# Making the queries of three head pairs inside the attention instead of ahead of it, and ordering the first phase by other durations

## The edit

In the first phase only the queries of head pair 0 are made (two heads, `qh` 0 and 1, instead of eight). The normalized query latent (QN) is stored to HBM (qn_spill) instead of the other queries. In the attention, for each of the 24 chunks of head pairs 1 to 3, the latent and the rotary table rows are loaded again, and two new fillers ("q", m, 0) and ("q", m, 1) make the chunk's two query heads with the rest of the query weight (WQ2, which is loaded early in the attention); VectorE multiplies them by the table (TABL) straight into the query buffer (QR), of which there are now 3 instead of 4. In the scheduler of the first phase the durations in WORK are replaced, STEP goes from 57 to 52, and the second and third dependent ScalarE instructions of a task (Ln, then Exp) become tasks of their own, with the lag of 0.25 us between them, so that others may be put between them. The y tile loses one of its four pair slots (`home`).

The scheduler:

```diff
-    ("P", "kvss"): 0.22, ("P", "qss"): 0.44, ("P", "qh"): 0.44, ("P", "sc"): 0.22, ("P", "pv"): 0.44, ("P", "eb"): 0.6, ("P", "b"): 0.22,
-    ("A", "sq"): 1.05, ("A", "rs"): 1.45, ("A", "kv"): 0.62, ("A", "ql"): 0.62, ("A", "kvss"): 1.45, ("A", "qss"): 1.45, ("A", "qs"): 0.62,
-    ("A", "gate"): 2.2, ("A", "sc"): 0.6, ("A", "yr"): 1.5, ("A", "eb"): 1.0, ("A", "sins"): 2.8, ("A", "late"): 7.0,
-    ("V", "h"): 1.0, ("V", "kr"): 2.2, ("V", "ks"): 0.72, ("V", "vs"): 0.72, ("V", "kvn"): 0.76, ("V", "qn"): 1.5, ("V", "qh"): 0.72,
-    ("V", "sg"): 0.72, ("V", "rsum"): 1.45, ("V", "y"): 0.6, ("V", "ind"): 4.5, ("V", "ebr"): 0.7, ("V", "b"): 1.4, ("V", "rope"): 4.6,
-    ("G", "sc"): 1.45, ("G", "yq"): 1.4, ("G", "vp1"): 4.0, ("G", "ebm"): 5.4,
-    ("S", "x"): 0.4, ("S", "q"): 0.4, ("S", "late"): 2.6, ("S", "tabx"): 0.9, ("S", "tabo"): 0.9, ("S", "kr"): 0.8, ("S", "g"): 0.4, ("S", "posi"): 1.3, ("S", "qr"): 1.7,
+    ("P", "kvss"): 0.216, ("P", "qss"): 0.432, ("P", "qh"): 0.432, ("P", "sc"): 0.31, ("P", "pv"): 0.432, ("P", "eb"): 0.6, ("P", "b"): 0.216,
+    ("A", "sq"): 0.946, ("A", "rs"): 0.56, ("A", "rsx"): 0.536, ("A", "kv"): 0.477, ("A", "ql"): 0.477, ("A", "kvss"): 0.56, ("A", "kvssx"): 0.536,
+    ("A", "qss"): 0.56, ("A", "qssx"): 0.536, ("A", "qs"): 0.477, ("A", "gate"): 0.477, ("A", "gateln"): 0.62, ("A", "gatex"): 0.536,
+    ("A", "sc"): 0.477, ("A", "yr"): 0.536, ("A", "yrx"): 0.536, ("A", "eb"): 1.0, ("A", "sins"): 2.8, ("A", "late"): 7.0,
+    ("V", "h"): 0.66, ("V", "kr"): 2.3, ("V", "ks"): 0.6, ("V", "vs"): 0.71, ("V", "kvn"): 0.66, ("V", "qn"): 1.33, ("V", "qh"): 0.6,
+    ("V", "sg"): 0.6, ("V", "rsum"): 1.43, ("V", "y"): 0.34, ("V", "ind"): 4.5, ("V", "ebr"): 0.7, ("V", "b"): 1.4, ("V", "rope"): 4.6,
+    ("G", "sc"): 1.23, ("G", "yq"): 1.22, ("G", "vp1"): 4.0, ("G", "ebm"): 5.4,
+    ("S", "x"): 0.4, ("S", "q"): 0.4, ("S", "late"): 2.6, ("S", "tabx"): 0.9, ("S", "tabo"): 0.9, ("S", "kr"): 0.8, ("S", "g"): 0.4, ("S", "posi"): 1.3, ("S", "qr"): 1.3, ("S", "qn"): 0.4,
 }
-WAY = {"x": 10.5, "q": 6.0, "late": 6.0, "tabx": 4.0, "tabo": 5.0, "kr": 4.0, "g": 7.0, "posi": 8.0, "qr": 10.0}
+WAY = {"x": 10.5, "q": 6.0, "late": 6.0, "tabx": 4.0, "tabo": 5.0, "kr": 4.0, "g": 7.0, "posi": 8.0, "qr": 10.0, "qn": 6.0}
...
-    STEP = 57.0
+    STEP = 52.0
     tasks, frees = {}, {}
+    stepped = set()
...
+
+    def second(entry, step):
+        return ("A", (entry[0] + step,) + entry[1:])
+
+    def add_second(entry, step, due, before=None):
+
+        first = ("A", entry) if before is None else before
+        add("A", (entry[0] + step,) + entry[1:], due, [first])
+        stepped.add((second(entry, step), first))
...
+            add_second(("rs", n), "x", at(w + 0.13))
...
             base += [("qs", j, u) for u in range(4)] + [("ql", j, 0), ("ql", j, 1), ("qss", j)]
         else:
             base = [("kv", a), ("ks", a), ("kvss", a), ("ql", j, 0), ("ql", j, 1), ("vs", a), ("qss", j), ("kv", o), ("kr", j), ("ks", o), ("kvss", o), ("qs", j, 0)]
-            for h in range(8):
-                base += [("qh", j, h)] + ([("vs", o)] if h == 1 else []) + ([("qs", j, h // 2)] if h in (3, 5, 7) else [])
+            base += [("qh", j, 0), ("vs", o), ("qh", j, 1)] + [("qs", j, u) for u in (1, 2, 3)]
...
-                    add("V", ("kvn", n), at(f) + 4, [("A", ("kvss", n)), late if n >= 4 else None])
+                    add("V", ("kvn", n), at(f) + 4, [("A", ("kvssx", n)), late if n >= 4 else None])
...
                 prev = latents[latents.index(("P", b)) - 1][1] if latents.index(("P", b)) else None if ("P", b) in latents else None
                 add("A", b, at(f) + 1, [("P", b)] + ([("V", ("kvn" if prev[0] == "kvss" else "qn", prev[1]))] if prev else []))
+                add_second(b, "x", at(f) + 1)
                 frees[b] = ("A", b)
...
-                    add("V", ("qn", j), at(f) + 5, [("A", ("qss", j)), ("P", ("qh", j - 1, 7)) if j else None])
+                    add("V", ("qn", j), at(f) + 5, [("A", ("qssx", j)), ("P", ("qh", j - 2, 1)) if j >= 2 else None, ("S", ("qn", j - 2)) if j >= 2 else None])
+                    add("S", ("qn", j), at(f) + 7, [("V", ("qn", j))])
...
             elif k == "qh":
                 h = b[2]
-                m = 4 * j + h // 2
                 add("P", b, at(f), [("V", ("qn", j)), D("wq"), ("P", ("qh", j, h - 1)) if h else None])
-                add("V", b, at(f) + 1, [("P", b), ("S", ("q", m - 3)) if m >= 3 else None, ("S", ("tabo", j)) if j else D("tab0")])
+                add("V", b, at(f) + 1, [("P", b), ("S", ("q", j - 3)) if j >= 3 else None, ("S", ("tabo", j)) if j else D("tab0")])
                 frees[b] = ("V", b)
                 if h % 2:
                     dead = [("P", en) for en in (("ks", o), ("kr", j), ("vs", o), ("ss", o), ("ql", j, 1))] if final and h == 1 else []
-                    add("S", ("q", m), at(f) + 2, [("V", b)] + dead)
+                    add("S", ("q", j), at(f) + 2, [("V", b)] + dead)
                 if h == 0 and j:
-                    add("S", ("tabo", j), at(f) - 10, [late if j >= 2 else None, ("V", ("qh", j - 1, 7))])
+                    add("S", ("tabo", j), at(f) - 10, [late if j >= 2 else None, ("V", ("qh", j - 1, 1))])
...
             add("P", g, at(f), [("V", ("h", 2 * g[1], 7)), D("w3g"), ("P", gate_no(c - 1)) if c else ("P", ("eb", 13))])
-            add("A", g, at(f) + 2, [("P", g), ("V", ("sg",) + gate_no(c - 2)[1:]) if c >= 2 else None, ("A", gate_no(c - 1)) if c else None])
-            add("V", ("sg",) + g[1:], at(f) + 4, [("A", g), ("S", ("g", g[1] - 2, g[2] // 4)) if g[1] >= 2 else None])
+            add("A", g, at(f) + 2, [("P", g), ("V", ("sg",) + gate_no(c - 2)[1:]) if c >= 2 else None, second(gate_no(c - 1), "ln") if c else None])
+            add_second(g, "ln", at(f) + 2)
+            add_second(g, "x", at(f) + 2, second(g, "ln"))
+            add("V", ("sg",) + g[1:], at(f) + 4, [second(g, "x"), ("S", ("g", g[1] - 2, g[2] // 4)) if g[1] >= 2 else None])
...
                 frees[en] = ("V", ("rsum", jc, i, g))
                 if g:
                     prev = ((pr - 1) // 4, (pr - 1) % 4) if pr else None
-                    add("A", ("yr", jc, i), at(f) + 7, [("V", ("rsum", jc, i, 1)), ("A", ("yr",) + prev) if pr else None])
-                    add("G", ("yq", jc, i), at(f) + 9, [("A", ("yr", jc, i)), ("V", ("y",) + prev) if pr else None])
+                    add("A", ("yr", jc, i), at(f) + 7, [("V", ("rsum", jc, i, 1)), ("A", ("yrx",) + prev) if pr else None])
+                    add_second(("yr", jc, i), "x", at(f) + 7)
+                    add("G", ("yq", jc, i), at(f) + 9, [("A", ("yrx", jc, i)), ("V", ("y",) + prev) if pr else None])
...
             work, due, after, t = tasks[k]
             if any(d not in done for d in after):
                 return None
-            ready[k] = max([t] + [done[d] + (lag if d[0] != k[0] else 0.0) for d in after])
+            ready[k] = max([t] + [done[d] + (lag if d[0] != k[0] or (k, d) in stepped else 0.0) for d in after])
```

The kernel:

```diff
-    q_dram = nc.dram_tensor("q_spill", [NSL, 128, 8, 512], BF16, kind="Internal").ap()
+    q_dram = nc.dram_tensor("q_spill", [NSL, 128, 2, 512], BF16, kind="Internal").ap()
+    qn_dram = nc.dram_tensor("qn_spill", [NSL, 128, 2, 512], BF16, kind="Internal").ap()
...
-        WQ = ca.get("wq", [128, 2, 1024], BF16)
+        WQ = ca.get("wq", [128, 2, 256], BF16)
         QST = [ca.get("qst%d" % i, [128, 2, 512], BF16) for i in range(3)]
+        QN = [ca.get("qn1", [128, 2, 512], BF16)]
         RS2 = ca.get("rs2", [128, 512], F32)
+        ca.p += 1024
...
-        QR = [pa.get("qr%d" % i, [128, 2, 512], BF16) for i in range(4)]
+        QR = [pa.get("qr%d" % i, [128, 2, 512], BF16) for i in range(3)]
+        QL = [pa.get("ql0", [128, 2, 512], BF16)]
...
-        YT = pb.get("yt", [128, 4, TO], BF16)
+        YT = pb.get("yt", [128, 3, TO], BF16)
+        WQ2 = pb.get("wq2", [128, 2, 768], BF16)
+        TABL = pb.get("tabl", [128, 512], F32)
+        QL += [pb.get("ql1", [128, 2, 512], BF16)]
...
+        home = (2, 0, 1, 2)
         slots = [(p, j, hh, s) for p, j in chunks for s in range(4 * j + 3) for hh in range(2)]
         sidx = {sl: k for k, sl in enumerate(slots)}
...
+        q_first = 0
+        for m in range(NSL, 4 * NSL):
+            begin = [sidx[chunks[m - n] + (0, 0)] for n in (2, 0)]
+            q_first = max(begin[0] + 2, q_first + 14)
+            for h in range(2):
+                assert q_first < begin[1] - 9
+                keys.append((("q", m, h), q_first, begin[1] - 9 + h))
...
-        for part, (lo, hi, more) in enumerate(((0, cut, 5 * n_os + len(keys) - 16), (cut, NS - 20, 3 * (len(split) - n_os) + 16))):
+        for part, (lo, hi, more) in enumerate(((0, cut, 5 * n_os + len(keys) - 16 + 8 * NSL), (cut, NS - 20, 3 * (len(split) - n_os) + 16 + 24))):
...
                     reader = max(reader, now + 1300.0) + (1400.0 if en[0] == "kn" else 700.0)
+                    if en[0] == "q":
```

(147 more changed lines are left out.)

38 lines of the change are left out of this document (22 added, 16 removed).

## The computation

```python
def mla_group(q_lat, kv_lat, k_rope, positions, q_a_norm, w_q_b, kv_a_norm, w_kv_b):
    B, S, _ = q_lat.shape
    q = (rmsnorm(q_lat, q_a_norm) @ w_q_b).reshape(B, S, MLA_HEADS, MLA_NOPE + MLA_ROPE)
    q_nope, q_pe = q[..., :MLA_NOPE], rope(q[..., MLA_NOPE:], positions)
    kv = (rmsnorm(kv_lat, kv_a_norm) @ w_kv_b).reshape(B, S, MLA_HEADS, MLA_NOPE + MLA_V)
    k_nope, v = kv[..., :MLA_NOPE], kv[..., MLA_NOPE:]
    k_pe = rope(k_rope, positions)
    ...   # causal: p = softmax((q_nope . k_nope + q_pe . k_pe) * (64 + 32) ** -0.5), o = p @ v, 8 heads of 64

def swa_group(q, k, v, positions, rel_bias, sinks):
    ...   # 8 query heads, 2 key heads of 64, window of 128 in blocks of 128, bias by distance, sinks

def reference(x, positions, norm_gain, w_in, q_a_norm, w_q_b, kv_a_norm, w_kv_b,
              sinks, rel_bias, w_out, final_norm):
    ...
        h = rmsnorm(x, norm_gain[layer])
        proj = h @ w_in[layer]
        q_lat, kv_lat, k_rope, q_s, k_s, v_s, gate = jnp.split(proj, offs, axis=-1)   # 256, 128, 32, 512, 128, 128, 1024
        o_a = mla_group(q_lat, kv_lat, k_rope, positions, ...)
        o_b = swa_group(q_s, k_s, v_s, positions, rel_bias, sinks[layer])
        y = jnp.concatenate([o_a, o_b], axis=-1) * jax.nn.silu(gate)
        x = x + y @ w_out[layer]
    return rmsnorm(x, final_norm)
```

## Where the time went without the edit

| What | Value |
|---|---|
| time, median of 3 runs (lowest to highest) | 1607.37 us (1599.32 to 1607.78) |
| span of the profiled execution, slowest core | 1603.7 us |
| spans of the 8 cores | 1591.8 to 1603.7 us |
| TensorE matmul busy | 1468.5 us (92%) |
| ScalarE busy | 1385.9 us (86%) |
| VectorE busy | 884.8 us (55%) |
| GpSimd busy | 316.4 us (20%) |
| chain that ended last, by engine | TensorE 74%, VectorE 9%, issue 7%, ScalarE 6%, DMA 2% |
| HBM read, written | 106.86 MB, 52.95 MB |

### Its profile

One profiled execution on the slowest core, in us unless ns is written; L12 is line 12 of the kernel. 1 busy time (PEld: TensorE's weight loads), 2 busy tenths in 40 slices (PEclk: granted clock), 3 DMA queues, 4 the chain that ended last, 5 costly groups with the idle time before them and its releaser, 6 DMA issues.

```text
span 1603.7 us, 56014 instructions; the slowest of 8 cores (1591.8 to 1603.7 us)
## 1 busy us (share of the span) xinstructions
PE 1468.5 (92%) x22931; PEld 738.9 (46%) x22978; DVE 884.8 (55%) x1184; ACT 1385.9 (86%) x1946; POOL 316.4 (20%) x295
## 2 busy tenths in 40 slices
PE   3889999999996899999999999999999999998993
PEld 1334444444432454455555444455544454454541
DVE  6868878877967552213554122464222356566657
ACT  3588888787774899999999999999999988898992
POOL 1224454445565110000110000011000010000000
PEclk9999999999997999999999999999999999999997
DMA  7963345335215311221122222211222031334444
GB/s 184 209 202 100 111 142 155 94 91 157 71 47 124 99 42 48 92 70 62 50 55 65 74 78 62 64 43 42 78 87 78 29 88 32 130 126 155 138 155 158
DMA packets 43961, 155.95 MB, mean 97 GB/s; under 512 B 5568, under 2 KB 7232, under 8 KB 41408
## 3 DMA queue, kind: packets, MB, share of 16 engines
q1 hardware_dynamic: 41696, 144.90, 28.7%
q0 software_dynamic: 2016, 7.47, 3.1%
HBM read 106.86 MB, written 52.95 MB: 100 GB/s over the span
## 4 chain that ended last, share of the span: by engine, by line
PE 74%; DVE 9%; issue 7%; ACT 6%; DMA 2%; POOL 1%; DVEq 0%; SPq 0%; POOLq 0%; ACTq 0%
PE psx L1128 26%; PE psx L974 13%; PE psx L1154 12%; PE psx L1170 6%; PE psx L1107 5%; ACT pt L1302 5%; PE psx L1024 2%; PE psx L1035 2%; DVE rc L1563 1%; PE psx L987 1%; PE psx L1045 1%; PE psx L1004 1%; PE psx L1091 1%; PE psx L1085 1%; DVE ob L1525 1%
## 5 line engine op out<-in xcount | busy, mean ns | idle before, releaser
L1302 ACT ACTIVATE pt<-psx 128x512 bf16<-128x512 f32 (+2 forms) x1306 | 1001.7, 898 | 54.2 <-PE psx L1128 50.3
L1128 PE MATMUL psx<-qr,kt 128*32 128x512 bf16 (+3 forms) x9216 | 744.4, 365 | 17.8 <-ACT pt L1302 9.9
L1128 PEld LDWEIGHTS psx<-qr,kt 128*32 128x32 bf16 x9216 | 300.7, 95 | 345.4 <-issue 239.2
L1154 PE MATMUL psx<-pt,vp 128*32 128x512 bf16 (+3 forms) x4608 | 340.0, 362 | 5.1 <-issue 3.5
L1509 DVE TENSOR_TENSOR rr<-psx,xo 128x512 f32<-128x512 f32 x128 | 88.0, 690 | 371.8 <-PE psx L1107 370.7
L1170 PE MATMUL psx<-pt,vp 128*32 128x512 bf16 (+3 forms) x2304 | 226.8, 363 | 2.1 <-issue 2.1
L1668 POOL TENSOR_TENSOR ps<-px,eb 128x512 bf16<-128x512 f32 x128 | 169.6, 1344 | 178.2 <-ACT px L1271 153.2
L1693 POOL COPY swp<-rc 64x512 f32<-64x512 f32 x31 | 19.5, 628 | 910.2 <-DVE rc L1548 910.2
L1107 PE MATMUL psx<-wo,g 128*32 128x512 bf16 x1792 | 156.2, 383 | 14.3 <-DVE g L1536 6.7
L1154 PEld LDWEIGHTS psx<-pt,vp 128*32 128x32 bf16 x4608 | 137.3, 96 | 65.0 <-issue 9.5
L974 PE MATMUL psx<-ho,w3g 128*128 128x512 bf16 x499 | 119.4, 383 | 5.6 <-DVE qst L1435 3.9
(11 more groups left out here) (140 smaller groups left out, 1599.1 us busy)
## 6 DMA issues: line engine op xcount, KB each, us to landing
xt<-xt SPq DMA_DIRECT2D x15, 2048.0 KB, 10.6
xo<-x_own SPq DMA_DIRECT2D x32, 512.0 KB, 4.3
r_spill<-rr SPq DMA_DIRECT2D x32, 512.0 KB, 3.1
xo<-r_spill SPq DMA_DIRECT2D x32, 512.0 KB, 4.3
out<-ob SPq DMA_DIRECT2D x32, 512.0 KB, 2.9
q_spill<-qst SPq DMA_DIRECT2D x32, 256.0 KB, 4.2
g_spill<-sg SPq DMA_DIRECT2D x16, 512.0 KB, 3.9
qr<-q_spill SPq DMA_DIRECT2D x32, 256.0 KB, 3.5
```

The costliest lines, as they stand in the source:

```text
L1128: m = e.matmul(PSX[rows, o:o + 512 - c0], lhsT=KT[hh][:, k0:k0 + 32], rhs=QR[m_ % 4][:, hh, c0:512], start=True, stop=not (diag and t == 0))
L1154: m = e.matmul(bank(VB)[32 * c:32 * c + 32, c0:512], lhsT=VP[:, kbs[t], 2 * hh, 32 * half:32 * half + 32], rhs=PT[(2 * d + hh) % 5][:, t, ...
L1302: m = e.activation(out=PT[k % 5][:, part, 0:w], in_=src, func=AF.Exp)
```

## Forecast, written ahead of the run

The prediction took TensorE to bound the first phase, and TensorE and ScalarE to be both nearly full in the attention. About 28 us gained less 13 us lost made 15 us under 1607, so 1592 us, range 1574 to 1610 us.

## Timing with the edit

New time over old: 1.0094, so slower.

The kernel got slower: 1615.62 us against 1605.69 us, each the median of 5 runs, 9.9 us or 0.6% more; the ratio over all runs counted is 1.0094, 95% interval 1.0058 to 1.0131. Four of the five runs of the changed kernel lie between 1615.35 and 1615.78 us, the fifth took 1634.69 us and lifts the ratio. Executions over 1.5% above the fastest of their kernel, in which cores of one die had a lower granted clock, are left out of all medians here. The forecast was 1592 us, faster, with a range of 1574 to 1610 us.

A forecast was written before the change was run, and what follows sets the result against it.

The forecast's parts named there:

- TensorE bounds the first phase, and all 20.7 us of the removed matmuls lie on the path: First phase: TensorE, busy 57.42 of 60 us in a steady stretch, is the limit; removing 96 matmuls saves 20.7 us.
- 2.5 us extra at the end of the phase, where the matmuls ran at a low clock: Last step of the first phase: its eight matmuls took 3.53 us at granted clock 0.80, so 2.5 us more saved.
- 2 us from the smaller weight load: Start-up stretch of the first phase, DMA busy 0.77: the query weight's load shrinks, saving 2 us.
- 3 us from the new order: Steady steps of the first phase: the new order recovers 3 us of TensorE's about 15 us of remaining idle time.
- The 20.7 us come back in the attention and cost 13 us: Attention, TensorE and ScalarE both nearly full: the added fillers partly fit into idle time and lengthen it by 13 us.
- 28 less 13: Whole kernel: first phase about 28 us shorter, attention 13 us longer, so 15 us shorter than 1607.
- The adverse case: Whole kernel: 23 us gained, 33 us lost in the attention, about 1617 us; slower by over 0.5% had chance 0.12.

## Review

### Why the prediction was wrong

The change moved the time the other way than forecast: 9.9 us slower by the medians (ratio 1.0094), where 15 us, about 0.9%, were expected to be won.

**The main cause.** The queries moved into the attention are made there by small matmul groups between the slots (query fillers). In three places such a filler stood 2 slots behind that of the chunk before. It needs the query latent and a table loaded from HBM, and there is one table, so its load could be issued only after VectorE had used the table for the chunk before; the latent's load is issued behind it. TensorE takes its instructions in a fixed order and stood for 10.6 us in all on the slowest core (10.3 to 12.9 us on the eight cores), once 4.70 us in a row, and ran at the lower of its two clock levels after that longest wait. With nothing changed but the fillers' places, the query fillers of two chunks at least 11 slots apart and most others shifted with them, these waits were gone, the attention went from 1084.4 to 1068.8 us and the kernel from 1615.6 to 1601.5 us, which is 0.17% under the kernel before (ratio 0.9983, interval 0.9968 to 0.9998). So the waits decided the sign. Of the 15.6 us, 13.7 us were gained in two of the three chunks that waited, the chunks j = 3 (the queries of the fourth 1024 positions) of head pairs 3 and 4, counted from 1. Without the waits the change gains some 3 us, not 15, because the first phase gave 17.5 us and not 28.

This is how one such place reads, the query filler in the chunk j = 3 of pair 3 on the slowest core (start us, us, instruction, wait before it):

```profile
1081.53 1.04 PE L1156 MATMUL psx<-ql,wq 128*32 128x512 bf16 x8 [4.70 <-DMA ql<-qn_spill]
```

After the wait, matmul groups that take 0.43 us from start to start take 0.85 us for some 4 us, and the stretch from 1078 to 1090 us has a granted clock of 0.72:

```profile
1078.00:1090.00 12.00, 8.43 (x108) 3.61 (x108) 1.38 (x2) 4.93 (x7) 0.00 (x0) 0.72 0.24 72
```

ScalarE is busy 4.93 of these 12 us. The cost is more than the wait: the chunk with this place grew by 7.8 us (28.4 to 36.2 us) where the wait was 4.70 us. From 1081.53 to 1086.83 us TensorE did six and a half groups in 5.30 us that take 2.8 us at 0.43 us each, so an estimate for the clock is 2.5 us; four more filler units in this chunk are 0.9 us. Not every such wait was followed by the lower level: in the chunk j = 3 of pair 2, TensorE waited 2.84 us until 814.50 us and went on at the full clock, the third value from the end here (1.00):

```profile
814.50:821.00 6.50, 6.41 (x113) 3.02 (x117) 2.76 (x4) 5.22 (x7) 0.00 (x0) 1.00 0.22 62
```

The Trainium skill, TensorE: Matmul & The Clock Gate, section "What's actually happening", says that the default of the clock is the throttled state and that activity releases it. The trace agrees at this place: the half-rate groups are the first ones after the wait of 4.70 us, and the full rate came back at 1086.83 us with the matmuls going on. The Trainium skill, PSUM — Partial Sum Buffer, section "Engine vs sequencer instructions", says that matmuls start and complete in program order. The trace agrees: the scores for ScalarE, which need nothing of that latent, came out only behind the filler that waited until 1081.53 us.

**Step by step.**

- *TensorE bounds the first phase, and all 20.7 us of the removed matmuls lie on the path.* Half right. In the steady steps it held: with the queries alone moved, the distance from the norm of tile 6 to that of tile 15 shrank by 11.2 us over four and a half steps, 2.5 us a step against the 2.6 us removed. Over the first steps nothing came: tile 3 was normalized at 88.4 us instead of 88.7 us, and tile 6 at 192.5 us instead of 192.4 us. Between 60 and 90 us DMA was busy all the time (1.01 before, 1.00 with the queries alone moved), with TensorE at 20 of 30 us in both. I had seen TensorE at 48.89 of 60 us from 60 to 120 us and still counted these steps at full price. Why nothing was gained from tile 3 to tile 6 either, where DMA was no longer full, I didn't settle.
- *2.5 us extra at the end of the phase, where the matmuls ran at a low clock.* Wrong. The last query multiplication came 25.0 us sooner, but the attention started only 17.5 us sooner. With the queries alone moved, the last window attention output came at 492.5 us instead of 508.0 us, as much sooner as the first exponential (15.5 us). So the end of the phase follows the window attention, not the queries.
- *2 us from the smaller weight load.* Not seen: the norm of input tile 2 came at 82.4 us instead of 74.1 us. With the queries alone moved its squares started at 58.7 us instead of 59.8 us, but its norm came at 75.7 us, so nothing was left of it.
- *3 us from the new order.* The net was 2.0 us, close by luck, as the sum of two larger terms that I had not forecast. The shorter durations made the list scheduler issue the load of input tile 3 ahead of that of tile 2. Tile 2 is needed first, and its squares started at 66.7 us instead of 59.8 us. With only these two loads put back, the attention started 4.8 us sooner. The rest of the new order was worth 6.8 us, more than I had allowed.
- *The 20.7 us come back in the attention and cost 13 us.* This is the step that failed and decided the sign: the attention got 26.8 us longer. The sum had no term for waits for the moved work's own loads, and 15.6 us went when the fillers were spaced. The size of the work itself is less certain. With half of the added matmuls taken out (10.4 us; the queries then lack half of the latent) the attention got 5.0 us shorter and the kernel 2.4 us. Doubled, the 5.0 us give an estimate of 10 us for all of it, not far from the 13, but attentions with one and the same plan measured 1084.4, 1084.7 and 1087.5 us. Nor are the 11.2 us that remained after the spacing all work: 4.7 us of them lie in the chunk j = 3 of pair 2, where TensorE then waited 2.7 us for VectorE's gate product, and 2.5 us in the chunk j = 3 of the first pair. There the plan has only 2 filler units (0.4 us) more, but a piece of the output projection now stands close behind its gate product, and TensorE waits 1.9 us for it, on all eight cores and in every kernel with the queries moved; before, no such wait lay in that chunk. This is its row in the changed kernel, from 545 to 560 us; no run took it away alone.

```profile
PE psx L1178 <- DVE ga L1666: 1.9, 1, 1.9
```

- *No term for the tail.* It grew by 4.0 us. Query fillers took places of the output projection in the last pair, so that by the kernel's plan the last chunk holds 57 units of it instead of 49. With the spacing it holds 60 and the tail was 37.9 us, against 36.4 us in the changed kernel and 32.4 us before. VectorE came late to the last accumulator, behind its backlog of finished output. The end of that backlog and the read of the accumulator, in the changed kernel, then the read in the kernel before:

```profile
1580.91 2.48 DVE L1621 SCALAR_TENSOR_TENSOR ob<-rr,ss,fg 128x1024 f32<-128x1024 f32 x2
1583.31 0.68 DVE L1641 COPY ya<-psx 128x512 f32<-128x512 f32 x1
```

```profile
1572.90 0.68 DVE L1545 COPY ya<-psx 128x512 f32<-128x512 f32 x1
```

  The last exponential ended at 1578.20 us here, so the read started 5.1 us after it; in the kernel before these were 1570.88 and 1572.90 us, 2.0 us apart. That makes 3.1 of the 4.0 us, read from the two traces and not tried by a run.

The sum as forecast was 28 less 13. As measured it was 17.5 less 26.8 and 4.0, so 10.5 us of the miss lie in the first phase, 13.8 us in the attention and 4.0 us in the tail. The adverse case that the prediction named, the full 20.7 us of work and 12 us of small waits at 24 chunk starts, 1617 us in all, had about the right size, in part by luck, since it counted the work in full and the first phase at 23 us, and half of the right mechanism: the waits were there, but three large ones in place of 24 small ones, and they were late loads that a wider spacing removes. The spacing and the old order of the two input loads were not run together.

### What to carry to other kernels

Work moved into a full in-order stream must be priced with its inputs: for each moved piece, ask when its load can be issued, what buffer and what earlier transfers hold it back, and how many places lie between that and its use. The chunk with a wait of 4.7 us grew by 7.8 us here, some 2.5 us of it by the lower clock behind the wait (an estimate). When a scheduler's table of durations is changed, compare the order of the few large loads before and after; two of them changing places cost 4.8 us here.

### What the runs showed that I had not expected

- TensorE was busy for 190.73 and 195.87 of 200 us in two stretches of the changed kernel's attention, 95 and 98%, and still gave back only 5.0 us of attention for 10.4 us of matmuls taken out.
- In the changed kernel two loads of 2 MB were issued 0.4 us apart (53.66 and 54.09 us): the squares of the tile issued second could start only at 69.38 us, 15.3 us after its issue, where the one issued first in the kernel before was there 9.8 us after its issue (52.35 and 62.20 us).
- In the changed kernel the latent of 256 KB landed in a median of 2.8 us, the table parts of 64 KB in 1.9 us. The loads were not slow; they were issued late.
